# Order of small steps in a transformer block's mixer: exponents and weight halves, the gate's mixing, a turning over

## The diff under test

In ScalarE's and VectorE's programs the next weight's high and low part, after each of the two Gelu products (u0, u1), is no longer made at the product's last step but at the next turning over, on ScalarE behind the exponents. The gate's first mixing comes after six chunks of u1 instead of four. Ahead of the fourth heads' first scores (round 12) stands the turning over of round 11, which came after them; there VectorE makes the softmax before the low part of a weight, which came first.

```diff
@@ mixer_order
-    fill += u1[:4] + [(2.5, ("sg_mix", 0, other(u1[0][1][4])))] + u1[4:]
+    fill += u1[:6] + [(2.5, ("sg_mix", 0, other(u1[0][1][4])))] + u1[6:]
...
             if i == 0:
                 fill_to(0, 0.2)
+            if i == pairs - CBLK:
+                order.append(("turn", i - 1))
             order.append(("scores", i))
         fill_to(i, 0.55)
-        if 1 <= i <= pairs:
+        if 1 <= i <= pairs and i != pairs - CBLK:
             order.append(("turn", i - 1))
@@ scalar_program, after_product
-                if group != "a1":
+                if group[0] != "u" and group != "a1":
                     prepare(t + 4)
@@ scalar_program, the walk through MIXER
+            owed = 0
             for kind, *of in MIXER:
...
                 elif kind == "turn":
...
                     else:
                         exponents(of[0] + 1)
+                    if owed:
+                        prepare(owed)
+                        owed = 0
...
                     if last:
                         after_product(group, t, b)
+                        if group[0] == "u":
+                            owed = t + 4
@@ vector_program, the walk through MIXER
-            products = 0
+            products = owed = 0
             for kind, *of in MIXER:
                 if kind == "scores":
+                    if of[0] and of[0] not in (LAST_HEADS, LAST_HEADS + 1):
+                        weight_factors(of[0] - 1)
+                    softmax(of[0])
                     if of[0] == LAST_HEADS:
                         low(W["q3"] + 4)
-                    elif of[0] and of[0] != LAST_HEADS + 1:
-                        weight_factors(of[0] - 1)
-                    softmax(of[0])
...
                 elif kind == "turn":
                     if of[0] == len(PAIRS) - 1:
                         weight_factors(of[0])
                         after_tile(W["out"] + AMONG_LAST_ROUNDS[1])
+                    elif owed:
+                        after_tile(owed)
+                        owed = 0
...
                     if last and group == "a1":
                         rows(loads.tile_load[t + 3])
+                    elif last and group[0] == "u":
+                        owed = t
```

## The program it belongs to

```python
z = h @ w_in                      # q, k, v (8 heads of 64), u and v of the gate, a and gate of the convolution
att = _neighbourhood_attention(q, k, v, kc, vc, rpb, rows)      # softmax over 256 local and 256 context keys
u = gelu(u);  v = _layernorm(gelu(v), ln_g, ln_b)
sg = u * (einsum("gpq,bnqgc->bnpgc", w_s, vr) + b_s)            # the gate's mixing
cv = silu(_group_layernorm(_dwconv(a * sigmoid(gate), w, b)))   # 31 taps
y = concatenate([att, sg, cv]) @ w_out
```

## Baseline

| what | value |
|---|---|
| time, median of 3 runs | 1332.92 us (1332.12 to 1333.14) |
| the profiled execution: its time, its span | 1332.01 us, 1330.7 us |
| TensorE matmul busy | 1315.6 us, 99% |
| VectorE busy | 884.4 us, 66% |
| ScalarE busy | 656.0 us, 49% |
| chain that ended last, TensorE's share | 94% |

### Its profile

How to read it: one execution, slowest core, us unless ns; L and a number is a source line. 1 busy time by engine, 2 the same in 40 slices (tenths; PEclk the granted TensorE clock), 3 DMA queues, 4 the chain that set the end, 5 groups by cost and what they waited for, 6 DMA issues and landing times.

```text
span 1330.7 us, 18503 instructions
## 1 busy us (share of the span) xinstructions
PE 1315.6 (99%) x7222; PEld 1112.0 (84%) x7222; DVE 884.4 (66%) x1286; ACT 656.0 (49%) x954; POOL 110.4 (8%) x145
## 2 busy tenths in 40 slices
PE   8999999999999999999999999999999999999998
PEld 6787877898888889999888778788898888888886
DVE  5679875785556666887445555444877866666897
ACT  5646778552333335664535455433724433334664
POOL 0001110002411100000011000110000500000000
PEclk9999999999999999999999999999999999999999
DMA  9747764437876754664575544586505634333664
GB/s 375 305 139 220 218 184 131 162 117 248 300 232 174 192 142 138 212 204 137 157 192 156 132 126 125 158 215 181 190 1 208 233 104 130 118 102 107 222 207 137
DMA packets 66805, 233.90 MB, mean 176 GB/s; under 512 B 7712, under 2 KB 10016, under 8 KB 65312
## 3 DMA queue, kind: packets, MB, share of 16 engines
q1 hardware_dynamic: 49040, 164.69, 36.1%
q0 software_dynamic: 17680, 68.03, 20.2%
HBM read 221.95 MB, written 54.00 MB: 207 GB/s over the span
## 4 chain that ended last, share of the span: by engine, by line
PE 94%; DVE 2%; DMA 1%; ACT 1%; issue 1%; SPq 0%; DVEq 0%; ACTq 0%
PE banks L775 23%; PE banks L779 23%; PE banks L776 23%; PE banks L1246 3%; PE banks L1247 3%; PE banks L1248 3%; PE banks L1543 3%; PE banks L1544 3%; PE banks L1542 3%; DMA early<-in_ada_turned 1%; PE banks L1096 1%; PE banks L950 1%; PE banks L1079 1%; PE banks L939 1%; PE banks L942 1%
## 5 line engine op out<-in xcount | busy, mean ns | idle before, releaser
L775 PE MATMUL banks<-h_hi,w_hi 128*128 128x512 f32 (+1 forms) x1152 | 440.7, 384 | 0.2 <-issue 0.2
L776 PE MATMUL banks<-h_hi,w_lo 128*128 128x512 f32 (+1 forms) x1152 | 437.0, 381 | 0.0
L779 PE MATMUL banks<-h_lo,w_hi 128*128 128x512 f32 (+1 forms) x1152 | 433.1, 381 | 0.0
L2213 DVE TENSOR_TENSOR w_lo<-raw_w,w_hi 128x1024 fp32r<-128x1024 f32 (+2 forms) x202 | 238.5, 1187 | 170.5 <-ACT w_hi L1580 170.4
L1580 ACT ACTIVATE w_hi<-raw_w 128x1024 fp32r<-128x1024 f32 (+2 forms) x202 | 201.8, 1005 | 194.3 <-PE banks L779 126.6
L775 PEld LDWEIGHTS banks<-h_hi,w_hi 128*128 128x128 f32 x1152 | 216.6, 188 | 46.1 <-issue 5.6
L776 PEld LDWEIGHTS banks<-h_hi,w_lo 128*128 128x128 f32 x1152 | 216.7, 188 | 39.7
L779 PEld LDWEIGHTS banks<-h_lo,w_hi 128*128 128x128 f32 x1152 | 214.3, 188 | 41.8 <-DVE h_lo L2454 0.3
L2282 DVE SCALAR_TENSOR_TENSOR exact<-banks,cols_sb,exact 128x510 f32<-128x510 f32 (+1 forms) x44 | 32.9, 748 | 30.1 <-ACT exact L2136 29.4
L2213 DVE TENSOR_TENSOR h_lo<-raw_w,h_hi 128x1024 fp32r<-128x1024 f32 (+1 forms) x39 | 43.7, 1126 | 11.7 <-ACT h_hi L1580 11.6
L2282 DVE SCALAR_TENSOR_TENSOR normed<-banks,cols_sb,normed 128x510 f32<-128x510 f32 (+1 forms) x66 | 49.2, 746 | 1.4 <-ACT normed L1880 0.5
(11 more groups left out here) (395 smaller groups left out, 2477.7 us busy)
## 6 DMA issues: line engine op xcount, KB each, us to landing
down_sums<-in_w_down POOLq DMA_DIRECT2D x80, 512.0 KB, 5.5
raw_w<-down_sums SPq DMA_DIRECT2D x50, 512.0 KB, 4.3
raw_w<-in_w_ffn_up SPq DMA_DIRECT2D x44, 512.0 KB, 4.4
raw_w<-in_w_up SPq DMA_DIRECT2D x44, 512.0 KB, 4.2
raw_w<-in_ada_rows SPq DMA_DIRECT2D x24, 512.0 KB, 4.5
raw_w<-in_w_down SPq DMA_DIRECT2D x20, 512.0 KB, 3.8
early<-in_ada_turned SPq DMA_DIRECT2D x8, 1024.0 KB, 18.5
raw_w<-in_w_gates SPq DMA_DIRECT2D x16, 512.0 KB, 4.6
```

What stands on the lines that cost most here:

```text
L775: e.matmul(dst, lhs_hi, rhs_hi, start=first, stop=False)
L776: e.matmul(dst, lhs_lo, rhs_hi, start=False, stop=False)
L779: return e.matmul(dst, lhs_hi, rhs_lo, start=False, stop=last)
L2213: e.tensor_tensor(lo[:, 0:n], raw[:, i % RAW, 0:n], hi[:, 0:n].bitcast(F32), ALU.subtract).then_inc(s_lo, 1)
```

## Forecast, written ahead of the run

TensorE, busy 99% of the span, was taken to bound the first mixer, so only waits could be won. Gains of 1.6 us less 0.3 us left about 1.3 us off 1332.9: 1331.6 us, 8 times in 10 between 1330.0 and 1333.1.

## Timing with the edit

About level: a run takes 0.17% more time than it did.

| | before | after |
|---|---|---|
| time, median of 22 runs each | 1332.86 us (1331.45 to 1334.51) | 1334.60 us (1332.55 to 1337.95) |
| ratio | | 1.0017, 95% interval 1.0011 to 1.0023 |
| the profiled execution: its time, its span | 1332.01 us, 1330.7 us | 1333.18 us, 1331.9 us |
| VectorE busy, ScalarE busy | 884.4 us, 656.0 us | 882.8 us, 656.2 us |

The account below looks back on a forecast made before the run.

Parts of the forecast that it names:

- The high part behind the exponents: Gelu blocks: the weight's high part moved behind the exponents frees scores' waits of 0.4 and 0.5 us; 0.3 us given back.
- The mixing two chunks later: Gate's first mixing: moving it two chunks later covers the 0.7 us wait for sg_v.
- The turning over: Fourth heads: it fills the queries' wait, but the output product waits longer; from 0.3 us won to 0.4 us lost.
- A way to slower: Later low parts hold softmax factors and output bank, eat the 1.6 us, add half a microsecond at two places: 1333.9 us.

## Review

### Why the prediction was wrong

The forecast was 1331.6 us, 1.3 us faster, between 1330.0 and 1333.1; measured were 1334.60 us, with the kernel before at 1332.86. The loss can be followed in one profile of each kernel, along TensorE's timeline from the turning over of round 7 to the first output product: this took 44.61 us before and 46.21 us after, 1.60 us longer. Of these, 1.02 us were lost up to the turning over of round 10, where two parts of the change act: the Gelu part (the next weight's halves made later after u0 and u1) and the mixing two chunks later. The other 0.58 us were lost behind it, by the turning over of round 11 put ahead of the fourth heads' scores.

**The main cause is that VectorE reads the banks of the gate's two mixings late, and the large products that write these banks next wait for it.** VectorE works in order, and two parts of the change each put something ahead of that reading.

The mixing two chunks later puts the reading of the first bank behind a softmax. In the changed kernel the first product of the last keys (k3), which writes this bank, waited 2.40 us. That is more than the 1.66 us of waits that the change took away up to there and just behind (0.71 us for sg_v, 0.44 and 0.51 us of scores). With the mixing moved alone the product waited 1.10 us.

The Gelu part puts the high part of the weight after u1 behind the exponents. VectorE, whose next step is the low part of that weight, stood still for it: 3.62 us with the Gelu part alone, 0.85 us before. It then read the second mixed bank late, and the product that writes this bank next waited 1.19 us. With the Gelu part alone the kernel took 1333.51 us, 1.22 us more than before. With VectorE's low part after u1 moved behind its reading of the mixed bank and all else the same, it took 1331.72 us. The Trainium skill says in "TensorE: Matmul & The Clock Gate", section "Architectural detail: the array is 16× 32×32, not 1× 128×128", that ScalarE and VectorE are "strict FIFO". This trace agrees: with the Gelu part alone two taps of the convolution stood behind the low part for those microseconds, and the softmax and the mixed bank behind them; with the low part moved, VectorE went through all four taps on end.

In the changed kernel the two delays overlap and do not add up. VectorE's wait, 3.07 us there, comes only after it has read the first bank, and TensorE, held up by then, loses 0.1 us more at the second. So up to the turning over of round 10 the Gelu part alone cost 1.44 us, the mixing alone 0.50 us and both together 1.02 us. With the mixing put back alone the wait of 2.40 us was gone and the kernel still took 1334.38 us, because the delay at the second bank then came out. A kernel with the mixing and the turning over, but without the Gelu part, was not run, so what the Gelu part costs in the changed kernel is known from the stretches alone: 0.52 us beyond the mixing, in one profile each.

Point by point:

- The high part behind the exponents was to free two rounds' scores, 0.9 us, with 0.3 us given back where softmax factors come late. This is the step that failed: VectorE's wait was named, but sized at 0.3 us and looked for at the softmax factors alone. That VectorE also frees the banks of the gate's mixings, which the next key products write, was left out; with the Gelu part alone this cost 1.19 us. Of the two waits of scores one was gone then and the other as long as before (0.48 us).
- The mixing two chunks later was to cover 0.7 us of waiting for sg_v, and it did. It was given no price, and this failed too: the two chunks carry it behind the scores of round 9, so behind that round's softmax on VectorE, with only two chunks of u1 instead of the values, the scores and four chunks between the mixing and the key product that writes its bank. With the mixing moved alone the kernel took 1332.92 us against 1332.27, with an interval that includes no change; the price shows in the trace, in the wait of 1.10 us.
- The turning over was to be worth nothing, from 0.3 us won to 0.4 us lost. The mechanism was right: softmax earlier, the next scores 0.4 us sooner (counted from the turning over of round 10), VectorE's series later, a longer wait at the output product. The term was mis-sized: that wait grew by 1.0 us, from 0.23 to 1.24 us, and the part cost 0.58 us.
- A way to slower was named, in which the later low parts hold the softmax factors and the output bank and the kernel takes 1333.9 us. It was right that the low parts could cost more than they win. But the bank that they held was that of a mixing, and the output bank was held by the turning over.

The 1.60 us are near the 1.74 us by which the medians differ, and below the 2.3 us of the ratio. The difference goes with the granted clock: of the 22 runs of the changed kernel, nine with a mean clock of 0.999 took 1333.5 us on average, and five with 0.997 or less 1337.2 us. That the longer waits bring such runs about is not settled: the clock fell at a wait in three profiles below but not at the same waits in others, and filling the wait at k3 with small products gave 1335.7 us, since they outlasted it.

### What to carry to other kernels

When a step is put off on one engine, look at every engine that waits for it in order, and list all that stands behind that wait: buffers that it frees count as much as results that it makes. Before a step is moved by a few places, write down which bank it holds and who writes that bank next; a shared pair of banks makes the distance to the next user part of the price. And where a trace shows one large new wait, undo its cause alone: if the time stays, a second delay stood hidden behind it, and the two have to be undone together or priced one by one.

### What the runs showed of the hardware

TensorE's clock fell in some profiles to half, 1.2 instead of 2.4 GHz, for some microseconds. In the changed kernel with the turning over put back this happened in a wait of 3.04 us ahead of the first product of the last keys. The view by windows (stretch; busy time and count of TensorE, its weight loads, VectorE, ScalarE, GpSimd; then the granted clock, DMA share and GB/s) shows it beginning before the products do:

```profile
179.00:180.00 1.00, 0.00 (x0) 0.00 (x0) 1.00 (x2) 0.98 (x2) 0.31 (x1) 1.00 1.02 424
180.00:181.00 1.00, 0.00 (x0) 0.00 (x0) 0.96 (x3) 0.99 (x2) 0.00 (x0) 0.73 0.97 403
181.00:182.00 1.00, 0.48 (x1) 0.50 (x2) 1.00 (x2) 0.98 (x2) 0.00 (x0) 0.50 1.02 418
...
187.00:188.00 1.00, 1.00 (x4) 0.53 (x3) 1.00 (x3) 0.00 (x0) 0.00 (x0) 0.86 0.95 184
```

In the timeline of the same kernel the products that follow start 0.43 us apart instead of 0.23 until 187 us:

```profile
186.35 0.63 PE L776 MATMUL banks<-h_hi,w_lo 128*128 128x512 f32 x1
186.78 0.63 PE L779 MATMUL banks<-h_lo,w_hi 128*128 128x512 f32 x1
187.21 0.44 PE L775 MATMUL banks<-h_hi,w_hi 128*128 128x512 f32 x1
187.48 0.40 PE L776 MATMUL banks<-h_hi,w_lo 128*128 128x512 f32 x1
187.72 0.40 PE L779 MATMUL banks<-h_lo,w_hi 128*128 128x512 f32 x1
```

From that first product to the turning over of round 9 it took 12.49 us, against 9.78 in the profile of the whole change, which has the same instructions there, a wait of 2.40 us before them and a clock of 1.00 throughout: the fall cost 2.71 us, nearly the wait over again. In two more kernels (the changed one with the mixing ahead of the scores, and with small products in the wait) the clock fell at a wait of 1.24 us, ahead of the first output product, and was 0.50 from 217 to 219 us; in the whole change the same wait left it at 1.00. A wait is not needed for it: with the mixing moved alone, the clock was 0.50 from 205 to 208 us, behind 16 products of two columns each and with no wait right before, and that took 1.52 us (15.91 us from the turning over of round 10 to the scores of round 13, against 14.39).
